# Hybrid decoder layer on eight cores: another order of the last tile, and another form of its end

**Profiler page.** The page is one execution under the profiler, slowest core; times in us unless marked ns, Lnnn a source line. Parts: engine busy times, 40 slices in busy tenths (PEclk is TensorE's granted clock), DMA queues, the critical chain, the costliest instruction groups (busy, mean ns, idle before and its releaser), DMA issues.

```text
span 552.5 us, 13452 instructions; the slowest of 8 cores (549.4 to 552.5 us)
## 1 busy us (share of the span) xinstructions
PE 507.6 (92%) x5092; PEld 342.9 (62%) x5092; DVE 293.7 (53%) x570; ACT 289.8 (52%) x565; POOL 257.8 (47%) x269
## 2 busy tenths in 40 slices
PE   1698889996899899999999999999999999999983
PEld 1286456883645567676584857676675848576751
DVE  4487475624332645646474745656474737556343
ACT  2374444760543465756556564657565574646540
POOL 5394342432355363545446363625555462735351
PEclk9899999999799899999999999999999999999998
DMA  8999999995022423323323223323224223213011
GB/s 162 201 165 192 177 179 178 167 184 120 39 99 38 161 59 68 96 59 97 69 87 48 78 59 69 95 63 103 59 87 73 85 46 88 59 30 96 1 50 38
DMA packets 43823, 52.82 MB, mean 96 GB/s; under 512 B 32688, under 2 KB 32816, under 8 KB 43760
## 3 DMA queue, kind: packets, MB, share of 16 engines
q1 hardware_dynamic: 38304, 33.31, 22.9%
q0 software_dynamic: 4896, 18.38, 20.2%
q10 hardware_dynamic: 560, 0.27, 0.3%
HBM read 52.77 MB, written 8.39 MB: 111 GB/s over the span
## 4 chain that ended last, share of the span: by engine, by line
PE 78%; DVE 6%; DMA 5%; issue 4%; ACT 3%; POOL 3%; DVEq 0%; ACTq 0%; POOLq 0%; SPq 0%
PE pb L356 26%; PE pb L345 26%; PE po L455 18%; DMA wreg<-x 3%; DMA hT<-hb 2%; PE pb L402 2%; PE po L416 1%; PE po L419 1%; PE pb L430 1%; DVE bo L799 1%; PE pb L391 1%; DVE t L833 1%; PE pb L471 1%; PE pb L466 1%; ACT wreg L581 1%
## 5 line engine op out<-in xcount | busy, mean ns | idle before, releaser
L1008 POOL TENSOR_TENSOR usg<-usg,t 128x1024 f32<-128x1024 f32 x16 | 37.7, 2358 | 61.3 <-DVE t L833 61.3
L345 PE MATMUL pb<-wi_v,hT 128*128 128x512 bf16 x256 | 61.5, 393 | 2.7 <-DMA wi_v<-w_in 2.7
L356 PE MATMUL pb<-hT,wi_ag 128*128 128x128 bf16 x1024 | 61.8, 222 | 0.0
L356 PEld LDWEIGHTS pb<-hT,wi_ag 128*128 128x128 bf16 x1024 | 60.4, 100 | 0.3
L356 PE MATMUL pb<-hT,wi_au 128*128 128x128 bf16 x1024 | 60.0, 219 | 0.0
L345 PE MATMUL pb<-wi_bg,hT 128*128 128x512 bf16 x256 | 59.1, 385 | 0.0
L356 PEld LDWEIGHTS pb<-hT,wi_au 128*128 128x128 bf16 x1024 | 57.9, 98 | 0.2
L345 PE MATMUL pb<-wi_av,hT 128*128 128x512 bf16 x256 | 57.9, 379 | 0.0
L985 POOL TENSOR_TENSOR edk<-cs 128x256 f32<-128x256 f32 (+1 forms) x48 | 43.9, 944 | 24.4 <-DVE cs L762 24.4
L1022 POOL TENSOR_TENSOR xr<-xr,t 128x1024 f32<-128x1024 f32 x15 | 35.2, 2347 | 40.2 <-DVE t L843 40.2
L619 ACT ACTIVATE bo<-vg,stat 128x1024 bf16<-128x1024 f32 x16 | 19.9, 1241 | 58.4 <-DVE stat L821 58.4
(11 more groups left out here) (166 smaller groups left out, 929.7 us busy)
## 6 DMA issues: line engine op xcount, KB each, us to landing
xr<-x SPq DMA_DIRECT2D x16, 512.0 KB, 4.1
out<-xr SPq DMA_DIRECT2D x15, 512.0 KB, 2.9
xn<-x SPq DMA_DIRECT2D x12, 512.0 KB, 5.3
wreg<-w_out POOLq DMA_DIRECT2D x2, 2048.0 KB, 32.0
wi_v<-w_in POOLq DMA_DIRECT2D x2, 1024.0 KB, 20.5
wi_bg<-w_in POOLq DMA_DIRECT2D x2, 1024.0 KB, 32.6
wi_av<-w_in POOLq DMA_DIRECT2D x2, 1024.0 KB, 40.3
wi_au<-w_in POOLq DMA_DIRECT2D x2, 1024.0 KB, 49.1
```

Source lines behind the costliest of these rows:

```text
L345: ins = te.matmul(pt[:, :], lhsT=hT[:, c, :], rhs=wi[what][:, c, :], start=(c == 0), stop=(c == 7))
L356: ins = te.matmul(pt[:, j * 128:(j + 1) * 128], lhsT=wi[what][:, c, j * 128:(j + 1) * 128], rhs=hT[:, c, :], start=(c == 0), stop=(c == 7))
L1008: ge.tensor_tensor(out=uT[:, :, :], in0=uT[:, :, :], in1=t1, op=ALU.mult).then_inc(s_u1, 1)
```

**Old kernel.**

| what | value |
|---|---|
| time, median of 3 runs (lowest to highest) | 555.75 us (554.84 to 557.04) |
| profiled execution, its slowest core | span 552.5 us |
| all cores of it | 549.4 to 552.5 us, mean granted clock 0.981 to 0.988 |
| busy: TensorE, VectorE, ScalarE, GpSimd | 92%, 53%, 52%, 47% |
| chain that ended last | TensorE 78%, VectorE 6%, DMA 5%, issue 4%, ScalarE 3%, GpSimd 3% |
| last tile, TensorE blocks | two au 3.74, two bg 3.62, two ag 3.74, output aoT part 3.61, boT part 3.61 us |
| last tile, ScalarE | gelu or silu of a half 0.60 us, square of a y half 0.60 and 0.19, a table load 1.28 us |
| last tile, VectorE and GpSimd | y half times root and post_g 0.70 us (two take 1.41), root of y 0.54, u times t1 2.35 us |
| granted clock, 517 to 545 us | 1.00 |

**Task.**

```python
D_MODEL, BATCH, SEQ = 1024, 8, 2048           # 8 channel groups, 4 heads, dk 128, dv 256
h = rmsnorm(x, pre_g)
z = h @ w_in                                  # 1024 -> 6160
a_u, a_v, a_gate, b_q, b_k, b_v, b_gate, b_lr = split(z)
# A: spatial gating inside chunks of 128 positions
vn = layernorm(gelu(a_v)); sp = causal(a_w_s) @ vn + a_b_s
a_out = gelu(a_u) * sp * silu(a_gate)
# B: gated linear attention, o_t = q_t S_t, S_t = diag(a_t) S_{t-1} + k_t v_t^T
log_a = log_sigmoid(b_lr @ w_a2 + b_a2) / 16
o = gla_chunked(b_q, b_k, b_v, log_a)
b_out = rmsnorm_per_head(o) * silu(b_gate)
y = concat([a_out, b_out]) @ w_out            # 2048 -> 1024
out = x + rmsnorm(y, post_g)
```

**Modification.** In the last tile the attention blocks (scores, spatial, bg, attention) go ahead of au and ag, and the transposes of bo ahead of the output matmuls. GpSimd multiplies u by t1 in two halves behind the attention's root. At the end VectorE multiplies each y half by post_g without the root, and one operation per half then multiplies by the root and adds x; the second half is stored from ScalarE's queue. The product kdT and its transposing DMA are left out of the last tile, where nothing reads them; the signal that the ring waits for now comes from keT.

```diff
--- before.py
+++ after.py
@@ -67,16 +67,15 @@
     for t in range(1, G):
         uses += [("av0", t), ("av1", t), ("sp0", t - 1), ("sp1", t - 1), ("ag0", t - 1), ("ag1", t - 1), ("au0", t), ("au1", t)]
     uses += [("sp0", G - 1), ("sp1", G - 1), ("ag0", G - 1), ("ag1", G - 1), ("lr", G), ("gl", G)]
-    for t in range(G, ntiles):
-        more = t + 1 < ntiles
+    for t in range(G, ntiles - 1):
         uses += [("v0", t), ("v1", t), ("av0", t), ("av1", t)]
-        uses += [("q", t), ("k", t), ("au0", t), ("au1", t)]
-        uses += [("lr", t + 1)] if more else []
+        uses += [("q", t), ("k", t), ("au0", t), ("au1", t), ("lr", t + 1)]
         uses += [("sc", t), ("sp0", t), ("sp1", t), ("bg0", t), ("bg1", t)]
-        uses += [("kv0", t), ("kv1", t)] if more else []
-        uses += [("ag0", t), ("ag1", t)]
-        uses += [("gl", t + 1)] if more else []
-    return uses + [("y0", ntiles - 1), ("y1", ntiles - 1), ("boT", ntiles - 1)]
+        uses += [("kv0", t), ("kv1", t), ("ag0", t), ("ag1", t), ("gl", t + 1)]
+    t = ntiles - 1
+    uses += [("v0", t), ("v1", t), ("av0", t), ("av1", t), ("q", t), ("k", t), ("sc", t), ("sp0", t), ("sp1", t)]
+    uses += [("bg0", t), ("bg1", t), ("au0", t), ("au1", t), ("ag0", t), ("ag1", t)]
+    return uses + [("boT", t), ("y0", t), ("y1", t)]
 
 
 def build_nc(ntiles=NT):
@@ -313,16 +312,15 @@
             if t == G:
                 store(2)
                 load_xr(4)
-            sy.wait_ge(s_kdT, t + 1)
-            sy.dma_start_transpose(out=kd[:, :].rearrange("p (h d) -> p h d", h=4), in_=flat(kdT)).then_inc(ld_kd, 16)
+            if t + 1 < ntiles:
+                sy.wait_ge(s_kdT, t + 1)
+                sy.dma_start_transpose(out=kd[:, :].rearrange("p (h d) -> p h d", h=4), in_=flat(kdT)).then_inc(ld_kd, 16)
             store(t - 1)
             if t + 1 < ntiles:
                 load_xr(t + 1)
         t = ntiles - 1
         sy.wait_ge(s_out, t + 1)
         sy.dma_start(out=out[t * 128:(t + 1) * 128, 0:512], in_=xr[t % NX][:, 0:512]).then_inc(st_out[t % NX], 16)
-        sy.wait_ge(s_yh, 1)
-        sy.dma_start(out=out[t * 128:(t + 1) * 128, 512:1024], in_=xr[t % NX][:, 512:1024]).then_inc(st_out[t % NX], 16)
         for i in range(NX):
             sy.wait_ge(st_out[i], 16 * (len(range(i, ntiles, NX)) + (1 if i == (ntiles - 1) % NX else 0)))
 
@@ -458,13 +456,13 @@
         def last_output(t):
 
 
+            transposed_bo(t)
             py = [claim(f"y{hh}", t) for hh in range(2)]
             for c0 in (0, 4):
                 te.wait_ge(s_al, c0 // 4 + 1)
                 for hh in range(2):
                     for fc in range(c0, c0 + 4):
                         te.matmul(py[hh][:, :], lhsT=aoT_[t][:, fc, :], rhs=wo[:, hh, fc, :], start=(fc == 0), stop=False, skip_group_check=True)
-            transposed_bo(t)
             te.wait_ge(s_boT, t + 1)
             for hh in range(2):
                 for fc in range(8, 16):
@@ -551,8 +548,7 @@
             by_feature("k", t)
             by_feature("au0", t)
             by_feature("au1", t)
-            if more:
-                low_rank(t + 1)
+            low_rank(t + 1)
             keys_and_scores(t)
             spatial(t)
             by_token("bg0", t)
@@ -560,8 +556,25 @@
             attend(t)
             by_feature("ag0", t)
             by_feature("ag1", t)
-            if more:
-                gate(t + 1)
+            gate(t + 1)
+
+        t = ntiles - 1
+        by_token("v0", t)
+        by_token("v1", t)
+        by_token("av0", t)
+        by_token("av1", t)
+        output(t - 1)
+        by_feature("q", t)
+        by_feature("k", t)
+        keys_and_scores(t)
+        spatial(t)
+        by_token("bg0", t)
+        by_token("bg1", t)
+        attend(t)
+        by_feature("au0", t)
+        by_feature("au1", t)
+        by_feature("ag0", t)
+        by_feature("ag1", t)
         last_output(ntiles - 1)
 
 
@@ -726,17 +739,22 @@
             gelu_v(t)
             norm_v(t)
             square_y(t - 1)
-            gelu_u(t)
             if more:
+                gelu_u(t)
                 copy_lr(t + 1)
             silu_b(t)
             square_o(t)
+            if not more:
+                gelu_u(t)
             silu_a(t)
             if more:
                 log_decay(t + 1)
+        t = ntiles - 1
         for hh in range(2):
-            pt = filled(se, f"y{hh}", ntiles - 1)
-            se.activation(out=t2[:, hh * 512:(hh + 1) * 512], in_=pt[:, :], func=AF.Square, accum_out=stat[:, 32 + 3 * hh:33 + 3 * hh]).then_inc(s_ssy, 1)
+            pt = filled(se, f"y{hh}", t)
+            se.activation(out=vg[:, hh * 512:(hh + 1) * 512], in_=pt[:, :], func=AF.Square, accum_out=stat[:, 32 + 3 * hh:33 + 3 * hh]).then_inc(s_ssy, 1)
+        se.wait_ge(s_yh, 1)
+        se.dma_start(out=out[t * 128:(t + 1) * 128, 512:1024], in_=xr[t % NX][:, 512:1024]).then_inc(st_out[t % NX], 16)
 
 
     def dve_program():
@@ -772,6 +790,9 @@
         def take_k(t):
             pk3 = filled(ve, "k", t)[:, :].rearrange("p (h t) -> p h t", h=4)
             ve.wait_ge(s_Ek, t + 1)
+            if t == ntiles - 1:
+                ve.tensor_tensor(out=keT[:, :, :], in0=pk3, in1=Ek_[t][:, :, 0:128], op=ALU.mult).then_inc(s_kdT, 1)
+                return
             ve.tensor_tensor(out=keT[:, :, :], in0=pk3, in1=Ek_[t][:, :, 0:128], op=ALU.mult).then_inc(s_ke, 1)
             ve.tensor_tensor(out=kdT[:, :, :], in0=pk3, in1=Ek_[t][:, :, 128:256], op=ALU.mult).then_inc(s_kdT, 1)
 
@@ -943,18 +964,19 @@
         t = ntiles - 1
         take_boT(t)
         ve.wait_ge(s_ssy, t + 1)
+        ve.tensor_tensor(out=t2[:, 0:512], in0=pb[number["y0", t] % NB][:, :], in1=pgB[:, 0:512], op=ALU.mult).then_inc(s_yn, 1)
         ve.tensor_scalar(out=stat[:, 36:37], in0=stat[:, 32:33], scalar1=1.0 / D, scalar2=EPS, op0=ALU.mult, op1=ALU.add).then_inc(s_mh, 1)
         ve.wait_ge(s_mh, 1)
         ve.wait_ge(s_ssy, t + 2)
         ve.tensor_scalar(out=stat[:, 33:34], in0=stat[:, 35:36], scalar1=1.0 / D, scalar2=stat[:, 36:37], op0=ALU.mult, op1=ALU.add).then_inc(s_msy, 1)
+        ve.tensor_tensor(out=t2[:, 512:1024], in0=pb[number["y1", t] % NB][:, :], in1=pgB[:, 512:1024], op=ALU.mult).then_inc(s_yn, 1)
+        ve.wait_ge(ld_xr[t % NX], 16 * (t // NX + 1))
+        ve.wait_ge(s_yn, t + 2)
         ve.wait_ge(s_ry, t + 1)
         for hh in range(2):
             hc = slice(hh * 512, (hh + 1) * 512)
-            pt = pb[number[f"y{hh}", t] % NB]
-            ve.scalar_tensor_tensor(out=t2[:, hc], in0=pt[:, :], scalar=stat[:, 34:35], in1=pgB[:, hc], op0=ALU.mult, op1=ALU.mult).then_inc(s_yn, 1)
-        ve.wait_ge(s_yn, t + 2)
-        ve.wait_ge(ld_xr[t % NX], 16 * (t // NX + 1))
-        ve.tensor_tensor(out=xr[t % NX][:, 512:1024], in0=xr[t % NX][:, 512:1024], in1=t2[:, 512:1024], op=ALU.add).then_inc(s_yh, 1)
+            ve.scalar_tensor_tensor(out=xr[t % NX][:, hc], in0=t2[:, hc], scalar=stat[:, 34:35], in1=xr[t % NX][:, hc],
+                                    op0=ALU.mult, op1=ALU.add).then_inc((s_out, s_yh)[hh], 1)
 
 
     def pool_program():
@@ -1088,21 +1110,24 @@
             root_v(t)
             root_y(t - 1)
             add_y(t - 1)
-            gated_u(t)
-            root_o(t)
             if t + 1 < ntiles:
+                gated_u(t)
+                root_o(t)
                 gated_a(t)
 
         t = ntiles - 1
-        ge.wait_ge(s_u1, t + 1)
+        root_o(t)
+        ge.wait_ge(s_t1, 2 * t + 2)
         for hh in range(2):
             gs = slice(4 * hh, 4 * hh + 4)
+            ge.wait_ge(s_u, 2 * t + hh + 1)
+            ge.tensor_tensor(out=uT[:, gs, :], in0=uT[:, gs, :], in1=t1[:, gs, :], op=ALU.mult).then_inc(s_u1, 1)
+        for hh in range(2):
+            gs = slice(4 * hh, 4 * hh + 4)
+            ge.wait_ge(s_u1, t + hh + 1)
             ge.wait_ge(s_sgT, 2 * t + hh + 1)
             ge.tensor_tensor(out=aoT_[t][:, gs, :], in0=uT[:, gs, :], in1=sgT[:, gs, :], op=ALU.mult).then_inc(s_al, 1)
         root_y(t)
-        ge.wait_ge(s_yn, t + 1)
-        ge.wait_ge(ld_xr[t % NX], 16 * (t // NX + 1))
-        ge.tensor_tensor(out=xr[t % NX][:, 0:512], in0=xr[t % NX][:, 0:512], in1=t2[:, 0:512], op=ALU.add).then_inc(s_out, 1)
 
     sp_program()
     pe_program()
```

**Outcome.** The edit hardly moved the run time (+0.29%).

| | before | after |
|---|---|---|
| time, median of 12 runs each | 555.76 us | 557.75 us |
| ratio of the comparable runs | | 1.0029, 95% interval 1.0016 to 1.0042 |
| profiled execution, slowest core | span 552.5 us (core 0) | span 556.1 us (core 7) |
| all cores of it | 549.4 to 552.5 us | 550.4 to 556.1 us |
| first q matmul of the last tile to the last add | 31.8 us | 32.6 to 32.7 us |

One of the 12 runs of the changed kernel took 596.34 us, with one die at a lower clock, and the ratio is that of the other runs. By it the change made the kernel slower by 1.6 us, with an interval from 0.9 to 2.3 us. The forecast was 0.6 us faster.

A forecast was written before the change was run, and what follows sets the result against it. It took TensorE, 92% busy, as the bound, so only the last tile changes: 0.7 us lost ahead of the tail, 1.3 us gained in it, net 0.6 us less, 555.75 - 0.6 = 555.2 us, range 553.6 to 557.3.

The forecast's parts named there:

- its work is the same as before: Last tile, TensorE behind the stop, from 524.0: unchanged block times, such as bg 3.5 us, with transposes ending at 537.2.
- unlikely way to slower: Last tile: the 2.6 us stop drops the clock to 1.2 GHz for bg, adding 3.5 us: 558.7 us; slower had chance 0.06.
- The length of the stop: Last tile, ahead of the scores: without au there, TensorE stands still about 2.6 us, until 524.0, waiting for keT.
- The middle of the tile: Last tile, aoT and boT: one more table load; output matmuls end at 545.5 against 544.76, a loss of 0.7 us.
- two waits of the new order: Last tile, TensorE: the old waits of 1.85 and 1.48 us become 2.6 and 1.1 us.
- The end of the tile: Tail behind the second y half: 4.6 us becomes some 3.4, a gain of 1.3 us, or 0.3 in the poor case.

**Why the prediction was wrong.**

The forecast was 555.2 us, 0.6 less than before; measured was 557.75 against 555.76, a ratio of 1.0029 (1.0016 to 1.0042). This is within the 0.5% that had a chance of 0.88, but on the other side of the time before, and above the end of the range, 557.3.

- **The main cause is the granted clock, and this step failed.** The forecast held that behind the new stop "its work is the same as before", and kept the fall of the clock as an unlikely way to slower. In the changed kernel TensorE stands still for 2.76 us between the k block and the scores, since the au blocks that filled this time now come later. Then the clock granted from the scores to the end of bg (the blocks of the b gate) is 0.72 instead of 1.00 on all eight cores, and the two bg blocks take up to 5.3 us instead of 3.6. With the stop filled by 48 matmuls that compute nothing of use, the clock stayed at 1.00 and bg took 3.6 us again, with the same work of VectorE and GpSimd beside it. The last y block ended 1.7 us earlier (27.7 us behind the first q matmul instead of 29.4), and that kernel took 552.06 us, 0.9974 of the time before.
- **Why it was missed.** The forecast looked at the clock of the last tile alone, where it is 1.00 through stops of 1.85 and 1.48 us. The profile of before has the stop to compare with in tile 4: scores that wait 2.59 us for VectorE, and behind them bg in 4.86 us at a clock of 0.71, on six of eight cores. Six of eight as the chance of a fall would have put the likeliest time on the slower side. As a chance it would still be a rough one: behind the same stop of tile 4 the clock fell on two to eight of the eight cores of six kernels, 38 of 48 in all.
- **The price of the clock's fall was mis-sized too.** The unlikely case had all of bg at half rate, 3.5 us more. The clock came back within the two blocks, and the price was 1.7 us. That this case's 558.7 us comes near the measured 557.75 is luck: with the price that was measured it gives 556.9.
- **The length of the stop was right.** Forecast 2.6 us, measured 2.76; the scores start 6.5 us behind the first q matmul, 6.3 by the forecast.
- **The middle of the tile was right.** With gelu moved between the two silus a table load more stands ahead of the aoT product. With the stop filled, the first aoT matmul came 20.7 us behind the first q matmul and the last y block ended at 27.7; the forecast has 20.6 and 27.8. This leaves 0.6 us of loss for the order without the clock, 0.7 by the forecast. The forecast had the two waits of the new order a little short: 2.6 and 1.1 us are only 0.4 more than the 1.85 and 1.48 of before, and measured were 2.76 and 1.29, 0.7 more. By the Trainium skill, page "ScalarE activation tables: per-element evaluation and per-set limits", section "What a function is on this engine", two functions in different sets lie one table load of 1283 ns apart. The trace agrees with 1.28 us for each of the two loads that the new order adds (on the page of the profile ScalarE's instructions go from 565 to 567).
- **The end of the tile was right.** Forecast 1.3 us of gain, measured 1.35: 3.31 us from the last y block to the last add instead of 4.66. Put into the old order alone, the new end took 551.83 us, 0.9966 of the time before. Put under the new order, the old end took 555.39 us, 1.0034 of it.
- **The sum.** Clock +1.7, rest of the order +0.6, end -1.35: +0.9 us in the last tile, 31.8 to 32.7 us from the first q matmul to the last add. The measured 1.6 us has an interval from 0.9 to 2.3, so this sum is at its edge. Up to that matmul the program is the same; it starts at 515.3 to 518.2 us on the cores of the execution before and at 515.4 to 521.1 in the one after, a scatter that is there already at tile 4's low-rank block (145.5 to 148.5 and 146.2 to 150.7 us), before the steady tiles. In four further kernels with the same program up to there it starts at 513.8 to 518.2. Whether some of the difference lies there stays open. The time and the last tile part in the other kernels too, by 0.3 to 0.7 us: the one with the stop filled gained 1.4 us in time (0.9 to 2.0) and 0.8 in the tile, the one with the new end alone 1.9 (1.2 to 2.5) and 1.35.
- **What undid it.** With au and its gelu alone put back ahead of the scores, and all the rest of the change kept, the kernel took 552.02 us, 0.9970 of the time before, and on seven of eight cores the last add came 2.0 us earlier behind the first q matmul than before. The new end alone gave 1.35 of them.

**What to carry to other kernels.**

Before moving a block that fills a wait of TensorE, price the wait twice: by its length, and by the clock behind it. Here 2.76 us of stop cost 1.7 us more in the blocks that followed, although the other waits of the same tile had left the clock alone. Look through the whole trace for a stop of about the same length and read the granted clock and the mean matmul behind it, on every core and in more than one profile, since some cores may escape. If the block has to move, try other work in its place: here even matmuls whose result nothing reads won the 1.7 us back.

Try the parts of a change alone. Here they added up: in the last tile the order lost 2.3 us and the end gained 1.35, each tried without the other, and together they gave the loss of 0.9 us. The end without the order took 0.9966 of the time before.

**What the runs showed of the hardware.**

- Stops of under 3 us were followed by the lower level of the clock, and equal stops did not act equally. A stop of 2.76 us in the last tile was on all 16 cores that had it (the changed kernel, and its order with the old end). One of 2.59 us in tile 4 of the kernel before was on six of eight, and the same stop in all six kernels on 38 of 48. Two stops of 1.5 and 1.2 us close together were on one of eight. The 1.85 and 1.48 us of the kernel before, with 3.6 us of matmuls between them, were on none.
- Work without use kept the clock: with 2.84 us of matmuls whose result nothing reads in the stop, the granted clock stayed at 1.00 on all eight cores, and the tile was 1.7 us shorter than the same tile without them.
- Small VectorE work was slow beside GpSimd. The 128x4 mean took 1.11 us while GpSimd multiplied u by t1 (530.68 to 533.03 in the trace before) and ended at 533.07, just behind it, as on all eight cores (0.02 to 0.04 us); it took 0.17 us in the changed kernel, where GpSimd was idle. The last add of 128x512 took 1.18 us beside GpSimd's add of the other half, in the kernel before and again under the new order; the fused multiply and add over tiles of the same size took 0.71 us with GpSimd idle. That the two hinder each other was not tried by itself.
